# The projections before two short convolutions: eight block products replaced by seven, with sums on GpSimd

**Profiler page.** One profiled execution on the slowest core, in us unless ns is written; L12 is line 12 of the kernel. 1 busy time (PEld: TensorE's weight loads), 2 busy tenths in 40 slices (PEclk: granted clock), 3 DMA queues, 4 the chain that ended last, 5 costly groups with the idle time before them and its releaser, 6 DMA issues.

```text
span 3467.7 us, 40866 instructions
## 1 busy us (share of the span) xinstructions
PE 3219.6 (93%) x16636; PEld 2008.8 (58%) x16636; DVE 1578.1 (46%) x3622; ACT 679.5 (20%) x1618; POOL 218.5 (6%) x261
## 2 busy tenths in 40 slices
PE   7997979999999999699999989997899999999997
PEld 3544656847874454566874445453456656566655
DVE  2325774767765653774345631587332222121211
ACT  2203641102210011552220020351110000000001
POOL 1100000001100110000110010032000000000000
PEclk9999999999999999899999999999899999999999
DMA  8421003644544343111223421102289999999997
GB/s 341 169 117 73 1 1 115 259 174 159 241 170 194 147 173 121 37 38 73 75 95 148 191 88 73 43 1 101 103 359 427 427 427 427 427 427 427 426 428 309
DMA packets 51979, 696.43 MB, mean 201 GB/s; under 512 B 6319, under 2 KB 6858, under 8 KB 9872
## 3 DMA queue, kind: packets, MB, share of 16 engines
q1 hardware_dynamic: 49264, 686.69, 48.4%
q0 software_dynamic: 2528, 7.13, 0.7%
HBM read 691.70 MB, written 2.10 MB: 200 GB/s over the span
## 4 chain that ended last, share of the span: by engine, by line
PE 76%; DMA 10%; DVE 9%; issue 2%; ACT 2%; POOL 1%; SPq 0%; DVEq 0%; POOLq 0%; ACTq 0%
PE psum L132 72%; PE psum L135 4%; DMA slab<-in_w_up 4%; DVE stats L154 2%; DMA slab<-in_w_gate 1%; ACT region L138 1%; DVE region L141 1%; DMA region<-in_w_up 1%; DMA hT<-in_w_up 1%; DMA region<-in_w_down 1%; DMA slab<-in_w_mod 1%; DMA slab<-in_w_down 1%; DMA hT<-in_w_gate 1%; DVE region L151 1%; DVE psum L141 1%
## 5 line engine op out<-in xcount | busy, mean ns | idle before, releaser
L132 PE MATMUL psum<-region 128*64 128x256 f32 (+9 forms) x3012 | 595.7, 425 | 67.4 <-ACT region L138 50.8
L132 PE MATMUL psum<-slab,region 128*64 128x256 f32 (+1 forms) x3104 | 604.5, 430 | 33.7 <-DMA slab<-in_w_down 14.7
L132 PE MATMUL psum<-slab,hT 128*128 128x512 f32 (+2 forms) x1408 | 556.8, 552 | 0.8 <-DVE hT L148 0.8
L132 PEld LDWEIGHTS psum<-region 128*64 128x64 f32 (+3 forms) x3012 | 336.7, 171 | 276.7 <-issue 155.9
L132 PEld LDWEIGHTS psum<-slab,region 128*64 128x64 f32 (+1 forms) x3104 | 306.6, 149 | 291.9 <-issue 184.2
L138 ACT ACTIVATE region<-psum 128x256 f32<-128x256 f32 (+2 forms) x410 | 152.4, 394 | 1617.5 <-PE psum L132 1297.3
L132 PE MATMUL psum<-hT,slab 128*128 128x256 f32 (+1 forms) x1444 | 421.2, 448 | 7.3 <-DVE hT L141 6.9
L132 PEld LDWEIGHTS psum<-slab,hT 128*128 128x128 f32 x1408 | 262.0, 193 | 267.6 <-issue 262.8
L132 PEld LDWEIGHTS psum<-hT,slab 128*128 128x128 f32 x1444 | 273.5, 192 | 132.2 <-issue 94.8
L141 DVE TENSOR_TENSOR region<-region 128x128 f32<-128x128 f32 (+6 forms) x443 | 137.7, 322 | 194.1 <-PE psum L132 172.9
L135 PE MATMUL psum<-ident,region 128*128 128x128 f32 x1176 | 185.4, 290 | 26.0 <-DVE region L151 10.0
(11 more groups left out here) (258 smaller groups left out, 3158.5 us busy)
## 6 DMA issues: line engine op xcount, KB each, us to landing
slab<-in_w_mlp_out SPq DMA_DIRECT2D x40, 2048.0 KB, 8.1
slab<-in_w_gate SPq DMA_DIRECT2D x38, 2048.0 KB, 29.4
slab<-in_w_down SPq DMA_DIRECT2D x37, 2048.0 KB, 28.3
slab<-in_w_up SPq DMA_DIRECT2D x35, 2048.0 KB, 26.7
slab<-in_w_mod SPq DMA_DIRECT2D x24, 2048.0 KB, 10.3
slab<-in_w_mlp_in SPq DMA_DIRECT2D x24, 2048.0 KB, 8.7
slab<-in_w_in SPq DMA_DIRECT2D x21, 2048.0 KB, 7.9
region<-in_w_up SPq DMA_DIRECT2D x20, 2048.0 KB, 24.2
```

The lines of the kernel that those rows point to most:

```text
L132: return self.real.matmul(out, lhsT, rhs, start=start, stop=stop) if self.real else Dry()
```

**Starting point.**

| | before |
|---|---|
| median of 3 runs | 3470.53 us (3469.86 to 3471.03) |
| the profiled execution, time / span | 3469.79 us / 3467.7 us |
| TensorE (PE) busy | 3219.6 us, 93% |
| VectorE (DVE) / ScalarE (ACT) / GpSimd (POOL) busy | 46% / 20% / 6% |
| chain that ended last, by engine | PE 76%, DMA 10%, DVE 9% |
| mean DMA rate, whole span | 201 GB/s |
| DMA busy share 2520 to 3467 us (experts) | 0.97, 413 GB/s |
| a 2 MB slab of these weights, issue to landing (median) | 7.9 us |
| granted clock (mean) | 0.973 |

**Reference program.**

```python
h = rms_norm_2(x, g_mix[l]) * (1 + sc1) + sh1
p = h @ w_in[l] + b_in[l]
q, k, v, o, gates, hx = jnp.split(p, split_pts, axis=-1)   # 512, 512, 512, 512, 16, 1536 columns
y_m = mlstm_mixer(q, k, v, o, gates, conv_qk_w[l], conv_qk_b[l], mlstm_norm_g[l])
filt = hyena_filters(seq_len, hy_w1[l], hy_b1[l], hy_w2[l], hy_b2[l], hy_w3[l], hy_freq[l], hy_deltas[l])
y_h = hyena_mixer(hx, conv_hy_w[l], conv_hy_b[l], filt, hy_bias[l], hyena_norm_g[l])
...
def centred_short_conv(u, w, b):        # three taps over the tokens
    ...
    for j in range(SHORT_CONV):
        y = y + up[:, j:j + S] * w[j]
# mlstm_mixer:  qk = silu(centred_short_conv(concat(q, k), conv_w, conv_b))
# hyena_mixer:  u = centred_short_conv(hx, conv_w, conv_b)
```

**Change tried.** A pair of 128-feature groups is now one "unit" (4 units for `qk`, 6 for `hx`). Its weights are cut into 2 x 2 blocks (128 output features by 512 input features each), and `hT` likewise (512 input features by 256 tokens). Winograd's form of Strassen's scheme needs seven block products in place of eight, each of 4 chunks with 256 tokens. Before them, four sums of weight blocks per unit are made on GpSimd and, once, four sums of token blocks on VectorE. After them, the seven results are combined: two PSUM reads by ScalarE, five by VectorE, and two additions on GpSimd. Two of the four ring slabs hold the sums and some of the results from the start of `qk` to the end of `hx`, so `vo` and `hx` load their weights through the other two. The load of the `dft` table now comes after that of the filter taps and waits for the end of `hx`. The order of the side chain's steps against the units changes as shown.

```diff
+class ConvSplit:
+    def __init__(self, k, sb):
+        self.k, self.sb = k, sb
+        tokens, rest = k.flat_slab("conv_tokens"), k.flat_slab("conv_sums")
+        self.T1, self.T2, self.T3, self.T4 = (
+            tokens[:, i * HC * HALF:(i + 1) * HC * HALF].rearrange("p (c t) -> p c t", t=HALF) for i in range(4))
+        self.B11, self.B12 = k.hT[:, 0:HC, 0:HALF], k.hT[:, 0:HC, HALF:]
+        self.B21, self.B22 = k.hT[:, HC:, 0:HALF], k.hT[:, HC:, HALF:]
+        self.buffers = [[rest[:, (3 * i + j) * 512:(3 * i + j + 1) * 512] for j in range(3)] for i in range(2)]
+        self.raw = [sb.raw, rest[:, 6 * 512:].rearrange("p (b t) -> p b t", t=T_X)]
+    def key(self, u):
+        return ("qk", u // 2) if u < QK_UNITS else ("hx", (u - QK_UNITS) // 2)
+    def blocks(self, u):
+        slab, at = self.k.slab(self.key(u)), u % 2 * 2 * P
+        first, second = slice(at, at + P), slice(at + P, at + 2 * P)
+        return slab[:, 0:HC, first], slab[:, HC:, first], slab[:, 0:HC, second], slab[:, HC:, second]
+    def sums(self, u):
+        return [b.rearrange("p (c f) -> p c f", f=P) for b in self.buffers[u % 2]]
+    def factors(self, u, i):
+        A11, A12, S3, A22 = self.blocks(u)
+        S1, S2, S4 = self.sums(u)
+        return ((A11, self.B11), (A12, self.B21), (S4, self.B22), (A22, self.T4), (S1, self.T1), (S2, self.T2),
+                (S3, self.T3))[i - 1]
...
+def pe_conv_unit(pe, k, cs, u, between=none):
+    pe.wait_ge(*k.ev("slab", cs.key(u)))
+    for i in (1, 2, 5, 6, 3, 7, 4):
+        pe_bank(pe, k, ("conv_split", u, i))
+        if i == 5:
+            pe.wait_ge(*k.ev("conv_weight_sums", u))
+        if u == 0 and i in (5, 6, 7, 4):
+            pe.wait_ge(*k.ev("conv_token_sums", {5: 1, 6: 2, 7: 3, 4: 4}[i]))
+        left, right = cs.factors(u, i)
+        for c in range(HC):
+            if u == 0 and i < 3:
+                pe.wait_ge(*k.ev("modulated", "mix", c + HC * (i - 1)))
+            mm = pe.matmul(cs.psum(u, i), left[:, c, :], right[:, c, :], c == 0, c == HC - 1)
+        mm.then_inc(*pe.done("conv_split", u, i))
+        if i == 4 and u % 2:
+            k.ev.same(("slab_read", cs.key(u)), "conv_split", u, 4)
+        if i in (5, 4):
+            between(i == 4)
+def act_conv_out(act, k, cs, u, i):
+    first = i == 1
+    dst = cs.rows(2 * u)[:, 0:HALF] if first else cs.rows(2 * u + 1)[:, HALF:]
+    act.wait_ge(*k.ev("conv_split", u, i))
+    if u >= 2:
+        act.wait_ge(*k.ev("conv", 2 * (u - 2) + (not first)))
+    made = (act.activation(dst, cs.psum(u, i), ACT.Identity, bias=k.b_conv[:, 2 * u:2 * u + 1]) if first
+            else act.activation(dst, cs.psum(u, i), ACT.Copy))
+    made.then_inc(*act.done("conv_out", u, i))
+    k.ev.same(("freed", ("conv_split", u, i)), "conv_out", u, i)
+def pool_weight_sums(pool, k, cs, u):
+    A11, A12, A21, A22 = cs.blocks(u)
+    S1, S2, S4 = cs.sums(u)
+    pool.wait_ge(*k.ev("slab", cs.key(u)))
+    if u >= 2:
+        pool.wait_ge(*k.ev("conv_split", u - 2, 3))
+    pool.tensor_tensor(S1, A21, A22, ALU.add).then_inc(*pool.step())
+    pool.wait_ge(*pool.stepped())
+    pool.tensor_tensor(S2, S1, A11, ALU.subtract).then_inc(*pool.step())
+    pool.tensor_tensor(A21, A11, A21, ALU.subtract).then_inc(*pool.step())
+    pool.wait_ge(*pool.stepped())
+    pool.tensor_tensor(S4, A12, S2, ALU.subtract).then_inc(*pool.done("conv_weight_sums", u))
+def pool_conv_split(pool, k, sb):
+    cs = ConvSplit(k, sb)
+    for u in range(CONV_UNITS):
+        if u + 1 < CONV_UNITS and u + 1 != QK_UNITS:
+            pool_weight_sums(pool, k, cs, u + 1)
+        fifth = cs.rows(2 * u + 1)[:, HALF:]
+        pool.wait_ge(*k.ev("conv_sum", u, 6))
+        pool.wait_ge(*k.ev("conv_out", u, 5))
+        if u >= 2:
+            pool.wait_ge(*k.ev("conv", 2 * (u - 2)))
+        pool.tensor_tensor(cs.rows(2 * u)[:, HALF:], cs.second(u), fifth, ALU.add).then_inc(*pool.done("conv_fourth", u))
+        pool.wait_ge(*k.ev("conv_fourth", u))
+        pool.wait_ge(*k.ev("conv_sum", u, 7))
+        pool.tensor_tensor(fifth, cs.rows(2 * u + 1)[:, 0:HALF], fifth, ALU.add).then_inc(*pool.done("conv_last", u))
+        if u + 1 == QK_UNITS:
+            pool_weight_sums(pool, k, cs, u + 1)
+def dve_conv_token_sums(dve, k, sb):
+    cs = ConvSplit(k, sb)
+    steps = k.cols("conv_bias_steps", CONV_UNITS)
+    for c in range(DC):
+        dve.wait_ge(*k.ev("modulated", "mix", c))
+    dve.wait_ge(*k.ev("slab_read", k.claimed["conv_tokens"]))
+    for i, (out, a, b) in ((1, (cs.T1, cs.B12, cs.B11)), (2, (cs.T2, cs.B22, cs.T1)), (3, (cs.T3, cs.B22, cs.B12)),
+                           (4, (cs.T4, cs.B21, cs.T2))):
+        dve.tensor_tensor(out, a, b, ALU.subtract).then_inc(*dve.done("conv_token_sums", i))
+        dve.wait_ge(*k.ev("conv_token_sums", i))
+    dve.tensor_tensor(steps, k.b_conv[:, 1::2], k.b_conv[:, 0::2], ALU.subtract).then_inc(*dve.done("conv_bias_steps"))
+def dve_conv_added(dve, k, cs, u, i):
+    first, fourth, third, second = (cs.rows(2 * u)[:, 0:HALF], cs.rows(2 * u)[:, HALF:], cs.rows(2 * u + 1)[:, 0:HALF],
+                                    cs.second(u))
+    dve.wait_ge(*k.ev("conv_split", u, i))
+    if i == 6:
+        dve.wait_ge(*k.ev("conv_out", u, 1))
+        if u >= 2:
+            dve.wait_ge(*k.ev("conv_fourth", u - 2))
+            dve.wait_ge(*k.ev("conv_sum", u - 2, 7))
+        made = dve.tensor_tensor(second, cs.psum(u, 6), first, ALU.add)
+    elif i == 2:
+        dve.wait_ge(*k.ev("conv_sum", u, 6))
+        made = dve.tensor_tensor(first, cs.psum(u, 2), first, ALU.add)
+    elif i == 3:
+        dve.wait_ge(*k.ev("conv_fourth", u))
+        made = dve.tensor_tensor(fourth, cs.psum(u, 3), fourth, ALU.add)
+    elif i == 7:
+        if u == 0:
+            dve.wait_ge(*k.ev("conv_bias_steps"))
+        made = dve.scalar_tensor_tensor(third, cs.psum(u, 7), k.cols("conv_bias_steps", CONV_UNITS)[:, u:u + 1], second,
+                                        ALU.add, ALU.add)
+    else:
+        dve.wait_ge(*k.ev("conv_last", u))
+        made = dve.tensor_tensor(third, cs.psum(u, 4), third, ALU.add)
+    made.then_inc(*dve.done("conv_sum", u, i))
+    k.ev.same(("freed", ("conv_split", u, i)), "conv_sum", u, i)
+def conv_ready(k, n):
+    if n % 2:
+        return [k.ev("conv_sum", n // 2, 4), k.ev("conv_last", n // 2)]
+    return [k.ev("conv_sum", n // 2, 2), k.ev("conv_sum", n // 2, 3)]
...
+    act.wait_ge(*k.ev("slab_read", k.claimed["conv_sums"]))
+    for u in range(QK_UNITS):
+        act_conv_out(act, k, cs, u, 1)
+        if u > 0:
+            act_silu(act, k, sb, 2 * u - 2)
+        act_conv_out(act, k, cs, u, 5)
+        if u > 0:
+            act_silu(act, k, sb, 2 * u - 1)
+    for j in (2 * QK_UNITS - 2, 2 * QK_UNITS - 1):
+        act_silu(act, k, sb, j)
...
 def dve_qk(dve, k, sb):
-    for j in range(8):
-        w = [k.conv_qk_w[:, 8 * n + j:8 * n + j + 1] for n in range(3)]
-        events = [k.ev("conv_in", j)] + ([k.ev("silu", j - 2)] if j >= 2 else [])
-        dve_short_conv(dve, sb.conv[:, j % 2, :], sb.raw[:, j % 2, :], w, k.conv_qk_b[:, j:j + 1], events, "conv", j)
-        if j >= MH:
-            dve.wait_ge(*k.ev("silu", j))
-            dve.tensor_scalar(sb.qkT[:, j, :], sb.qkT[:, j, :], MD ** -0.5, None, ALU.mult).then_inc(*dve.done("key", j))
+    cs = ConvSplit(k, sb)
+    for u in range(QK_UNITS + 1):
+        if u > 0:
+            dve_conv_added(dve, k, cs, u - 1, 4)
+            dve_qk_conv(dve, k, sb, cs, 2 * u - 2)
+        if u < QK_UNITS:
+            dve_conv_added(dve, k, cs, u, 6)
+            dve_conv_added(dve, k, cs, u, 2)
+        if u > 0:
+            dve_qk_conv(dve, k, sb, cs, 2 * u - 1)
+            dve_key(dve, k, sb, 2 * u - 2)
+        if u < QK_UNITS:
+            dve_conv_added(dve, k, cs, u, 3)
+            dve_conv_added(dve, k, cs, u, 7)
+        if u > 0:
+            dve_key(dve, k, sb, 2 * u - 1)
...
-    def between(j, _):
-        if j < CHAIN_STEPS:
-            pe_chain(pe, k, sb, j)
-        if j > 0:
-            transposes(j - 1)
-    pe_feature_gemm(pe, k, "hx", 1536, k.hT, T_X, none, between)
+    for u in range(QK_UNITS, CONV_UNITS):
+        def between(last):
+            j = 2 * (u - QK_UNITS) + last
+            if j < CHAIN_STEPS:
+                pe_chain(pe, k, sb, j)
+            if j >= 2:
+                transposes(j - 2)
+        pe_conv_unit(pe, k, cs, u, between)
+    transposes(10)
     transposes(11)
...
-    for j in range(12):
-        act_conv_in(act, k, sb, "hx", j, 8 + j, k.b_hx)
-        if j < CHAIN_STEPS:
-            act_chain(act, k, sb, j)
+    for u in range(QK_UNITS, CONV_UNITS):
+        act_conv_out(act, k, cs, u, 1)
+        act_conv_out(act, k, cs, u, 5)
+        for j in (2 * (u - QK_UNITS), 2 * (u - QK_UNITS) + 1):
+            if j < CHAIN_STEPS:
+                act_chain(act, k, sb, j)
+            if j >= 2:
+                to_tokens(j - 2)
...
+    for u in range(QK_UNITS, CONV_UNITS + 1):
+        j = 2 * (u - QK_UNITS)
```

(118 more changed lines are left out.)

**After the run.** Run time stayed within half a per cent, up by 0.26%.

The changed kernel took 3479.16 us (median of 12 runs, 3476.39 to 3482.8) against 3470.47 us for the kernel before in the same sessions (12 runs). The ratio is 1.0026, with a 95% interval of 1.0018 to 1.0033: slower by 8.7 us. The profiled execution took 3479.03 us with a span of 3477.2 us.

What follows compares the result with a forecast made beforehand. The prediction took TensorE to bound both projections. Saving 17.2 us of matmuls, less 3 for the side chain and 2 at the end, gave about 12 us, with a little more for slips: 3458.5 us, between 3451 and 3466.

Steps and rivals of the forecast that it cites:

- Seven products in place of eight save 17.2 us of matmuls: Both projections: ten units take 120.4 us of matmuls instead of 137.6, 17.2 us less; at worst 126 us, 11 less.
- What is added lies mostly beside the matmuls: Both projections: GpSimd sums (6.7 us of every 12) and five PSUM additions per unit fit beside TensorE's work.
- The side chain (small serial steps between the units) costs 3 us and the end 2 us, both as waiting: Second projection: sine steps precede VectorE's result additions, delaying a transposition, 3 us; two convolutions after the last product, 2 us.
- The way to a slower kernel that the prediction named: Ten units: two-slab ring or late weight sums stall TensorE some 2 us each, 20 us, about 3475 us; slower 0.04.
- All that follows shifts alike: After the second projection: everything starts earlier by what remains of the gain, experts' transfers included.

**Why the prediction was wrong.**

The forecast was 3458.5 us, 12 us faster; the kernel took 3479.2 us, 8.7 us slower. The main cause: the sums that the change puts on GpSimd, and the gate multiplications that now come behind them, hold up VectorE's operations in SBUF (the on-chip memory that both engines work in), and in the second projection TensorE waits for VectorE. With those sums cut to 128x4 elements and the multiplications moved into the middle projection, all else equal, the kernel took 3458.6 us; those 20.5 us are as much as the distance between forecast and result. That this lands on the forecast is partly luck: from the first transposition of the normed input to the first matmul behind the second projection its trace is 9.5 us shorter than the one before (226.1 us against 235.6), not 12.

- **Seven products in place of eight save 17.2 us of matmuls.** Right in mechanism and size. Eight instructions of 256 columns start every 1.73 us at the upper clock, so a unit of 56 takes 12.1 us, and the first projection went from 55 to 48.2 us with no wait. In the second, TensorE's busy time fell only from 100.5 to 95.4 us even with GpSimd relieved, where 10.3 us were to go. The rest is about what the lower clock costs there: the mean granted clock was 0.91 in place of 0.96, so 18% of 103.5 us stood at half speed and not 8% of 107.4 us, an estimate of 9.3 us lost against 4.3.
- **What is added lies mostly beside the matmuls.** This is the step that failed. The forecast added up busy shares, 6.7 us of GpSimd in every 12 and VectorE at 45%, and took both as room. It treated the two engines as independent. They are not: in the second projection, under GpSimd's sums, four scans of 8x128 took 4.60 us in place of 1.36, an addition of 8x1 took 1.19 us in place of 0.15, three multiply-adds of 64x512 took 4.98 us in place of 2.12. Cutting the sums alone gave 3466.5 us, 12.7 us back.
- **The Trainium skill has the rule.** "SBUF — State Buffer", section "Who interferes with whom", says that a VectorE instruction with two SBUF inputs contends with a GpSimd instruction that reads SBUF, that copies and `tensor_scalar` can in their two-port modes, and that one with at most one SBUF input outside these modes does not. This case's traces agree: the scans, the two-input additions and multiply-adds were stretched, and so were some copies (four of 128x16: 2.03 us in place of 0.41) and some `tensor_scalar` (0.42 us became 1.37, 0.55 became 4.97). Additions with one operand in PSUM kept 0.42 us under GpSimd's sums in the first projection, where two multiply-adds of 128x511 took 3.31 us in place of 1.54. By that rule the operations at risk could have been listed from the kernel.
- **Nothing was said of GpSimd's other work.** The multiplications of the output gates by the norm's gain used to run in the middle of the second projection, under a `tensor_scalar` of 4.78 us that nobody waited for. Behind the new loop they fell on the last convolution, which TensorE waits for: 4.97 us for a `tensor_scalar` of 0.55 us, and a wait of 6.60 us. Moved ahead, the wait was 2.17 us and the kernel 3.6 us faster. The 4.78 us stood in the trace of the kernel before, as a warning of both points.
- **The side chain (small serial steps between the units) costs 3 us and the end 2 us, both as waiting.** Without GpSimd's load the sum was near and its make-up was not. The second projection took 103.5 us, where 107.4 less 10.3 would be 97.1: 6.4 us more, but only 1.2 us of it idle time (8.1 in place of 6.9) and the rest busy time that the lower clock drew out. The waits for the last two convolutions were 2.17 and 1.31 us, where before there was one of 2.56. With GpSimd's load the idle time was 21.1 us. VectorE's order alone is not the cause: with one convolution put ahead of the side chain's even steps the kernel still took 3478.9 us, a wait of 2.12 us gone and the next grown to 6.11.
- **A term was missing, the clock behind each wait.** After waits of 2.1 to 6.6 us of TensorE the granted clock was at 0.50, and 8 instructions took 3.62 us, as long as 16 do at 1.00. (One such stretch has no wait in front of it: it follows the products of 16 columns, in the kernel before as well.) The same matmuls of the second projection were busy 101.7 us in the change and 95.4 us with GpSimd relieved, so 6 us of the loss are clock and 13 us are waiting.
- **The way to a slower kernel that the prediction named, stalls of TensorE from the ring of two weight slabs or from late weight sums, 3475 us, did not occur.** That the measured time lies near that figure is chance. In the second projection every wait of TensorE over 1 us in the changed kernel was released by VectorE or ScalarE, none by a load or by GpSimd directly.
- **The start, of which nothing was said.** GpSimd's first sums run from 2010.96 us, under the last norm on VectorE; the norm's last `tensor_scalar` took 1.48 us in place of 0.49, and the wait before the transpositions grew from 0.72 to 1.71 us. No run took this apart.
- **All that follows shifts alike.** This held: the profiled executions differ by 9.5 us in all, and by 9.8 us between the normed input and the end of the second projection.

**What to carry to other kernels.**

Before work goes to GpSimd because it is idle, list VectorE's operations that will run beside it. Here those with two SBUF inputs, and copies and `tensor_scalar` inside SBUF, were held until the GpSimd operation above them ended, whatever their size, and additions with one operand in PSUM were not. It costs little where VectorE has slack, as in the first projection, and a great deal where TensorE waits for VectorE's queue; so put the GpSimd work where VectorE's chain is slack, and look where the work that GpSimd already had will land. A wait on TensorE is to be priced with the slower clock behind it, here about 6 us on top of 13.

**What the runs showed of the hardware.**

- The size of the VectorE operation hardly matters under contention: 8x1 elements took up to 1.19 us instead of 0.15, 64x512 took 1.65 us instead of 0.69, 128x511 took 1.64 us instead of 0.75. Each is about 1 us more, a little less than the 1.27 us of one GpSimd addition of 128x512.
- Of four GpSimd multiplications issued without a wait between them, one `tensor_scalar` of 128x512 sat out all four (4.97 us beside 4.92 us; 4.78 us beside 4.94 us in the kernel before). Beside the weight sums, most of which wait for the one before, a `tensor_scalar` of 64x512 took 1.37 us in place of 0.42. Whether those waits make the difference was not tried.
- GpSimd is held as well. Its additions of 128x512 took 1.26 us with nothing beside them, up to 1.72 us beside VectorE's multiply-adds of 64x512 and 128x511, and 2.13 us beside a VectorE addition of 128x1024 in the first projection.
